# A hybrid decoder layer on eight cores: the first four tiles projected by weight block, with the gate weights in other buffers

**Profile.** How to read it: one execution, slowest core, us unless ns; L and a number is a source line. 1 busy time by engine, 2 the same in 40 slices (tenths; PEclk the granted TensorE clock), 3 DMA queues, 4 the chain that set the end, 5 groups by cost and what they waited for, 6 DMA issues and landing times.

```text
span 705.3 us, 14047 instructions; the slowest of 8 cores (700.6 to 705.3 us)
## 1 busy us (share of the span) xinstructions
PE 613.7 (87%) x4180; PEld 306.4 (43%) x4180; DVE 521.2 (74%) x1409; ACT 347.1 (49%) x561; POOL 336.9 (48%) x220
## 2 busy tenths in 40 slices
PE   0145786899999999999999899999999999999963
PEld 0122343444545554554454444444545454555431
DVE  1001276966987998899996569986988898889986
ACT  0030242755654665454566555745744674445441
POOL 4001032553644564566666026643644564456654
PEclk9998798999999999999999989999999999999995
DMA  8999997592644244436538766462453223323222
GB/s 164 195 179 177 180 231 217 148 259 59 197 103 97 83 113 97 97 87 197 177 87 194 261 183 199 124 191 83 140 159 97 83 83 83 83 83 84 76 83 105
DMA packets 67562, 97.68 MB, mean 138 GB/s; under 512 B 44032, under 2 KB 49408, under 8 KB 64928
## 3 DMA queue, kind: packets, MB, share of 16 engines
q1 hardware_dynamic: 60688, 81.58, 41.3%
q0 software_dynamic: 6800, 15.21, 13.7%
HBM read 79.99 MB, written 24.38 MB: 148 GB/s over the span
## 4 chain that ended last, share of the span: by engine, by line
PE 67%; another core or an unknown queue 10%; DVE 7%; DMA 5%; issue 4%; ACT 3%; SPq 1%; POOL 1%; DVEq 0%; POOLq 0%; ACTq 0%
PE ps L314 35%; PE ps L361 13%; PE ps L331 8%; DMA xt<-wout 4%; PE ps L387 2%; PE ps L349 2%; PE ps L471 1%; PE ps L422 1%; DMA xT_s<-srT 1%; ACT qaT L636 1%; PE ps L483 1%; PE ps L425 1%; PE ps L484 1%; DMA srs<-sld 1%
## 5 line engine op out<-in xcount | busy, mean ns | idle before, releaser
L361 PE MATMUL ps<-wog,mixT 128*128 128x512 bf16 x528 | 123.4, 388 | 7.2 <-DVE gS L1003 5.5
L1055 POOL TENSOR_TENSOR ot<-ot,lnw_bc 128x1024 f32<-128x1024 f32 x32 | 75.2, 2350 | 109.6 <-ACT ot L682 107.7
L1076 POOL TENSOR_TENSOR qkr<-rA,rB 128x1024 bf16<-128x1024 f32 x33 | 83.2, 2522 | 33.8 <-DVE rB L817 29.2
L361 PEld LDWEIGHTS ps<-wog,mixT 128*128 128x128 bf16 x528 | 52.1, 99 | 72.4 <-issue 13.4
L1063 POOL TENSOR_TENSOR scr<-scr,smalls_s 128x1 f32<-128x1 f32 x33 | 21.3, 647 | 126.8 <-DVE scr L880 126.8
L1057 POOL TENSOR_TENSOR ot<-ot,lnb_bc 128x1024 f32<-128x1024 f32 x32 | 75.7, 2366 | 5.2 <-DVE scr L839 0.4
L674 ACT ACTIVATE mixed<-rc,scr 128x128 bf16<-128x128 f32 x132 | 42.3, 391 | 59.6 <-POOL scr L1069 59.6
L918 DVE TENSOR_TENSOR Pr<-ps,maskR_s 128x512 bf16<-128x512 f32 x33 | 22.8, 691 | 63.7 <-PE ps L377 63.7
L314 PE MATMUL ps<-wsb_vr,hT 128*128 128x512 bf16 x264 | 65.0, 390 | 5.1 <-DMA wsb_vr<-w_vr 5.1
L314 PE MATMUL ps<-wsb_ga,hT 128*128 128x512 bf16 x264 | 64.0, 386 | 2.4 <-DMA wsb_ga<-w_ga 2.1
L314 PE MATMUL ps<-wsb_gr,hT 128*128 128x512 bf16 x264 | 63.2, 383 | 2.7 <-DMA wsb_gr<-w_gr 2.7
(11 more groups left out here) (153 smaller groups left out, 1116.2 us busy)
## 6 DMA issues: line engine op xcount, KB each, us to landing
xT_s<-xT SPq DMA_DIRECT2D x8, 2048.0 KB, 11.1
xt<-xp SPq DMA_DIRECT2D x32, 512.0 KB, 4.5
yp<-ot SPq DMA_DIRECT2D x31, 512.0 KB, 2.7
tabt<-tabs SPq DMA_DIRECT2D x33, 128.0 KB, 4.3
wog<-wada POOLq DMA_DIRECT2D x2, 1024.0 KB, 16.6
sld<-wada POOLq DMA_DIRECT2D x2, 1024.0 KB, 42.0
cch<-wada POOLq DMA_DIRECT2D x2, 1024.0 KB, 49.0
sld<-srT SPq DMA_DIRECT2D x8, 256.0 KB, 5.7
```

The lines of the kernel that those rows point to most:

```text
L361: ins = e.matmul(bank(2 + nh), mixT[:, kc, :], wog[:, kc, nh * 512:(nh + 1) * 512], start=kc == 0, stop=kc == 7)
L1055: e.tensor_tensor(o, o, lnw_bc[:], ALU.mult).then_inc(p_lnw, 1)
L1076: e.tensor_tensor(qkr[:].rearrange("p h d -> p (h d)"), rA[:], rB[:], ALU.add).then_inc(p_qk, 1)
```

**Starting point.**

| what | before |
|---|---|
| time, median of 3 runs (lowest to highest) | 707.84 us (707.74 to 709.5) |
| the profiled execution: its time / span of the slowest core | 706.85 us / 705.3 us |
| spans of the eight cores | 700.6 to 705.3 us |
| mean granted TensorE clock of the cores | 0.966 to 0.976 |
| busy in the span: PE / DVE / ACT / POOL | 613.7 (87%) / 521.2 (74%) / 347.1 (49%) / 336.9 (48%) us |

**Task.**

```python
def _front(x, c, w_ada, b_ada, w_in):
    cond = jax.nn.silu(c) @ w_ada + b_ada                 # (1024 -> 3072)
    shift, scale, gate = jnp.split(cond, 3, axis=-1)
    h = x * (1.0 + scale[:, None, :]) + shift[:, None, :]
    z = h @ w_in                                          # 3328 columns
    q_a, k_a, v_a, g_a, q_r, k_r, v_r, g_r = jnp.split(z, SPLIT_POINTS, axis=-1)
    return (q_a, k_a, v_a, g_a, q_r, k_r, v_r, g_r), gate

def _back(x, gate, o_a, g_a, o_r, g_r, gn_w, w_out, ln_w, ln_b):
    # o_r is normalised over each head and scaled by gn_w
    mixed = jnp.concatenate([o_a * jax.nn.silu(g_a), o_r * jax.nn.silu(g_r)], axis=-1)
    y = mixed @ w_out
    r = ALPHA * x + gate[:, None, :] * y
    # LayerNorm over the row with ln_w, ln_b

# prompt, per sequence of 2048 rows: front, sliding-window attention over 128 keys with sinks (o_a),
# rotation of q_r and k_r, chunkwise retention over chunks of 128 rows carrying a state (o_r), back
# sample rows: the same with cached keys, values and a cached state
```

**Change tried.** The prologue projects the first four tiles instead of one: each block of input weights is applied to all four before the next block. Their results go to eight banks in pairs and then to buffers of their own (`sld`, `cch`, `tg`, `gS`, `rc` are used as such). Units 0, 1 and 2 no longer project the tile that follows. The blocks of w_ada are used in the order 0, 2, 1, 3, the first half of the modulation starts after two of them, and twelve matmuls whose result is not used stand ahead of the first projections. The gate weights load into `lnw_bc`, `lnb_bc`, `rA` and `rB` instead of `sld` and `cch`. The second group's modulation and chunks move from slots 2 and 3 to slots 0 and 1, its x is loaded earlier, the fold of the group-norm weight into w_out moves to the end of unit 1, the output projection of tile 0 to the end of unit 1, and its gating and row statistics to unit 2. The core of the diff:

```diff
+    early = [sld[:].rearrange("p a b -> p (a b)").bitcast(BF16), cch[:]]
+    early_qkr = [early[0][:, k * 1024:(k + 1) * 1024].rearrange("p (h d) -> p h d", h=8) for k in range(3)]
+    early_vr = [early[0][:, 3072:3584], early[0][:, 3584:4096], early[1][:, 0:512]]
+    early_vr = [v.rearrange("p (h d) -> p h d", h=4) for v in early_vr]
+    early_sg = [early[1][:, 512 + k * 1024:1536 + k * 1024] for k in range(2)]
...
+    gate_w = [[b[:].bitcast(BF16).rearrange("p (c n) -> p c n", c=4) for b in pair] for pair in ((lnw_bc, lnb_bc), (rA, rB))]
...
-    TSLOT.update({2: [(1, 0), (1, 1)], 3: [(1, 2), (1, 3), (1, 4)]})
+    TSLOT.update({0: [(1, 0), (1, 1)], 1: [(1, 2), (1, 3), (1, 4)]})
...
-    HSLOT = {2: [(1, 0, 8)], 3: [(2, 0, 4)], 4: [(2, 4, 8)], 7: [(3, 0, 4)], 8: [(3, 4, 8)], 15: [(5, 0, 3), (5, 3, 5), (5, 5, 8)],
+    HSLOT = {0: [(1, 0, 8)], 3: [(2, 0, 4)], 4: [(2, 4, 8)], 7: [(3, 0, 4)], 8: [(3, 4, 8)], 15: [(5, 0, 3), (5, 3, 5), (5, 5, 8)],
...
+    E_TILES = 4
+    E_PAIR = [6, 4, 2, 0]
+
+    def tab_of(u):
+        return rc[:].rearrange("p h d -> p (h d)")[:, (u - 2) * 256:(u - 1) * 256] if 2 <= u < E_TILES else tabt[:, u % 2, :]
+
+    def rot_of(u):
+        return (tg[:], gS[:]) if u in (1, 3) else (rA[:], rB[:])
+
+    def qkr_of(u):
+        return early_qkr[u - 1] if 0 < u < E_TILES else qkr[:]
+
+    def vr_of(u):
+        return early_vr[u - 1] if 0 < u < E_TILES else vr_b[:]
+
+    def sg_of(u):
+        return early_sg[u - 2] if 2 <= u < E_TILES else sg[:, u % 2, :]
...
-                e.wait_ge(d_wa[4 + nh], 16)
+                e.wait_ge(d_wa[4 + nh], 32)
                 for kc in range(8):
-                    ins = e.matmul(bank(2 + nh), scG[:, kc, :], stage[2 + nh][:, kc, :], start=kc == 0, stop=kc == 7)
+                    ins = e.matmul(bank(2 + nh), scG[:, kc, :], gate_w[nh][kc // 4][:, kc % 4, :], start=kc == 0, stop=kc == 7)
...
-        for g in range(4):
+        for g in (0, 2, 1, 3):
...
+        e.wait_ge(v_scG, 1)
+        for k in range(12):
+            e.matmul(bank(4), scG[:, 0, :], scG[:, 0:4, :], start=True, stop=True)
+        e.wait_ge(a_hT, 2)
         e.wait_ge(d_wi["q"], 16)
+        e.wait_ge(v_cond, 4)
         for c in range(4):
-            project_T(0, c, 4 + c)
+            project_T(0, c, 1 + 2 * c)
         e.wait_ge(d_wi["ka"], 16)
         e.wait_ge(a_T, 1)
-        project_T(0, 4, 4)
-        e.wait_ge(v_cond, 4)
+        project_T(0, 4, 1)
         e.wait_ge(d_wi["qr"], 16)
-        project(0, 0, "qr", None)
+        for t in range(E_TILES):
+            project(t, E_PAIR[t], "qr", None)
         e.wait_ge(d_wi["kr"], 16)
-        project(0, 1, "kr", t_zqk)
+        for t in range(E_TILES):
+            e.wait_ge(a_T, 5 if E_PAIR[t] == 0 else 1 + E_PAIR[t] // 2)
+            project(t, E_PAIR[t] + 1, "kr", t_zqk)
         e.wait_ge(d_wi["vr"], 16)
-        e.wait_ge(a_T, 4)
-        project(0, 7, "vr", t_zvr)
+        for t in range(E_TILES):
+            e.wait_ge(v_rot, at(t))
+            project(t, E_PAIR[t], "vr", t_zvr)
+        e.wait_ge(d_c1, 80)
+        qk_transposes(0, E_PAIR[0] + 1)
+        e.wait_ge(d_wi["va"], 16)
+        for t in range(E_TILES):
+            for kc in range(8):
+                ins = e.matmul(bank(1, t * 128, (t + 1) * 128), h_src(t, kc), wsb["va"][:, kc, :], start=kc == 0, stop=kc == 7)
+            ins.then_inc(t_zva, 1)
         e.wait_ge(d_wi["ga"], 16)
-        project(0, 2, "ga", None)
+        for t in range(E_TILES):
+            e.wait_ge(a_vr, at(t))
+            project(t, E_PAIR[t], "ga", t_zga)
         e.wait_ge(d_wi["gr"], 16)
-        project(0, 3, "gr", t_zg)
-        e.wait_ge(d_c1, 80)
-        qk_transposes(0)
-        e.wait_ge(d_wi["va"], 16)
-        project(0, 1, "va", t_zva)
+        for t in range(E_TILES):
+            if t == 0:
+                e.wait_ge(a_qkrT, 1)
+            if t == 3:
+                e.wait_ge(a_va, 4)
+            project(t, E_PAIR[t] + 1, "gr", t_zg)
...
+            pro = E_TILES <= u + 1 < U
...
-                if nxt:
+                if pro:
                     project(u + 1, 0, "qr", None)
...
-                if nxt:
+                if pro:
                     e.wait_ge(a_va, at(u))
                     project(u + 1, 1, "kr", t_zqk)
...
                 if u == 1:
-                    e.wait_ge(v_sg, at(u))
                     gate_columns()
...
+                if pro:
                     project(u + 1, 7, "vr", t_zvr)
-                e.wait_ge(v_sg, at(u))
-                if u == 1:
-                    e.wait_ge(v_g0, 1)
-                    e.wait_ge(v_g1, 1)
-                    e.wait_ge(v_gS, 1)
+                e.wait_ge(v_sg, max(at(u), E_TILES))
                 if u == U - 1:
                     e.wait_ge(d_mt, 16 * u)
                     out_half(0).then_inc(t_y0, 1)
                     attend(u, n)
                     out_half(1).then_inc(t_y, 1)
                 else:
-                    if u > 0:
+                    if u > 1:
+                        if u == 2:
+                            e.wait_ge(v_gy0, 1)
+                            e.wait_ge(v_gy, 1)
                         out_projection(u - 1)
...
                     if u in TSLOT:
                         qk_transposes(u + 1)
-                    if u > 0:
+                    if pro:
                         e.wait_ge(v_gy0, u)
-                    project(u + 1, 2, "ga", None)
+                        project(u + 1, 2, "ga", None)
                     if u not in TSLOT:
                         qk_transposes(u + 1)
-                    if u > 0:
+                    if pro:
                         e.wait_ge(v_gy, u)
-                    project(u + 1, 3, "gr", t_zg)
+                        project(u + 1, 3, "gr", t_zg)
                     chunk_in_four(u)
                     chunk_in_seven(u, 2)
-                    project(u + 1, 1, "va", t_zva)
+                    if u == 1:
+                        e.wait_ge(v_g0, 1)
+                        e.wait_ge(v_g1, 1)
+                        e.wait_ge(v_gS, 1)
+                        out_projection(0)
+                    if pro:
+                        project(u + 1, 1, "va", t_zva)
...
+        e.wait_ge(v_cond, 2)
+        modulate(0, 0, 4)
         e.wait_ge(v_cond, 4)
-        modulate(0, 0, 8)
+        modulate(0, 4, 8)
         for c in range(5):
-            evacuate_T(0, c, 4 + c % 4)
-        evacuate_vr(0)
-        tanh_gates(0)
-        evacuate_qkrT(0)
-        evacuate_va(0)
+            evacuate_T(0, c, 1 + 2 * (c % 4))
+        for t in range(E_TILES):
+            evacuate_vr(t, E_PAIR[t])
+        evacuate_qkrT(0, E_PAIR[0] + 1)
+        e.wait_ge(t_zva, E_TILES)
+        for t in range(E_TILES):
+            evacuate_va(t, t * 128)
+        for t in range(E_TILES):
+            e.wait_ge(t_zga, at(t))
+            if t == 0:
+                e.wait_ge(p_qk, E_TILES)
+            else:
+                e.wait_ge(v_sga, t)
+            e.activation(out=tg[:, 0:512], in_=bank(E_PAIR[t]), func=AF.Tanh, scale=0.5).then_inc(a_tga, 1)
+        for t in range(E_TILES):
+            e.wait_ge(t_zg, at(t))
+            if t > 0:
+                e.wait_ge(v_sg, t)
+            e.activation(out=tg[:, 512:1024], in_=bank(E_PAIR[t] + 1), func=AF.Tanh, scale=0.5).then_inc(a_tg, 1)
...
-                if u == 1:
-                    fold_group_weight()
...
+                if E_TILES <= u + 1 < U:
                     evacuate_vr(u + 1)
-                if u == 2:
+                if u == 0:
                     modulate(1, 0, 8)
                 if u in SPREAD:
                     modulate(*HSLOT[u][0])
                 scale_groups(u)
...
+                    if E_TILES <= u + 1:
+                        tanh_gates(u + 1)
                     for index, (g, c) in enumerate(todo[1:]):
                         evacuate_T(g, c, 4 if index == 0 else 7)
-                    evacuate_va(u + 1)
+                    if E_TILES <= u + 1:
+                        evacuate_va(u + 1)
+                    if u == 1:
+                        fold_group_weight()
+                    if u == 2:
+                        scale_out(0)
...
+            if u >= 2:
+                e.wait_ge(p_qk, u if u >= E_TILES else u - 1)
+            cc = tab_of(u)[:, 0:128].unsqueeze(1).broadcast_to([P, 8, 128])
+            e.tensor_tensor(rot_of(u)[0].rearrange("p (h d) -> p h d", h=8), banks(bk).rearrange("p (h d) -> p h d", h=8), cc, ALU.mult)
...
+        for t in range(E_TILES):
+            rotate_cos(t, E_PAIR[t])
+            rotate_sin(t, E_PAIR[t])
+        for t in range(E_TILES):
+            e.wait_ge(a_tga, at(t))
+            e.scalar_tensor_tensor(sg_of(t)[:, 0:512], tg[:, 0:512], 1.0, bank(E_PAIR[t]), ALU.add, ALU.mult).then_inc(v_sga, 1)
+        for t in range(E_TILES):
+            e.wait_ge(a_tg, at(t))
+            e.scalar_tensor_tensor(sg_of(t)[:, 512:1024], tg[:, 512:1024], 1.0, bank(E_PAIR[t] + 1), ALU.add,
```

(125 more changed lines are left out.)

89 lines of the change are left out of this document (43 added, 46 removed).

**Outcome.** The kernel now needs 1.8% more time.

The changed kernel took 721.73 us (median of 4 runs, 720.03 to 722.29), the kernel before 708.53 us in the runs beside it. The ratio is 1.0181 with a 95% interval of 1.0163 to 1.0198: slower by 13 us, or 1.8%. Some executions of every kernel here show a lower clock on the cores of one die and take longer; ratios use none of them, and where all executions of the kernel before beside a run were of that kind, no ratio is given.

The account below looks back on a forecast made before the run. Weight loads bound the start to about 79 us, then four-tile blocks on the matrix engine. Unit 0 starts 9 us later, but unit 4 near 161 instead of 169: 707.8 - 8, about 699.5 us, between 690.5 and 705.5.

Parts of the forecast that it names:

- the start of unit 4 at 161 us: After units 0 to 3: unit 4 starts near 161 us instead of 169, a gain of 8 us.
- The weight loads bound the start and the matrix engine has room there; four tiles make it the limit: Prologue: a block lands every 6 us, the matrix engine used under 2; four tiles take about 7 us per block.
- The prologue ends at 93 us: Prologue: from 56 us the matrix engine needs about 37 us, so unit 0 starts near 93 instead of 84.
- Unit 0, about 15 us: Unit 0: second group's modulation before its chunks, about 15 us, to 108.
- Unit 2, about 15: Unit 2: two tiles' gating and row statistics on the vector engine, about 15 us.
- Unit 1, about 23 us: Unit 1: chunks, gate columns, three gate additions, four folds of 1.15 us before tile 0's output projection; about 23, to 131.
- Unit 3, 14 to 16 us: Unit 3, just ahead of unit 4: about 14 to 16 us.
- The gain stays to the end, as the matrix engine is busy nearly throughout: From unit 4 on: matrix engine busy nearly throughout, so the 8 us gain should stay, giving about 699.5 us.
- The way to a slower time that was named: Four-tile blocks at low clock, fold and gate additions late: units 0 to 2 give back everything, about 711 us; slower 0.08.

**Why the prediction was wrong.**

The forecast was 699.5 us, 8 us faster; the kernel took 721.7 against 708.5 us, 13 us slower, ratio 1.0181 (1.0163 to 1.0198).

**The main cause.** The forecast let the prologue grow by 9 us and units 0 to 3 shrink by 17 (85 to 68 us). The prologue grew by 13.7 us (unit 0 starts at 99.4 instead of 85.7 us, medians over the cores), and the units shrank by 2.9 only (83.3 to 80.4). Two things kept them from shrinking, each shown by a run. First, the work that was taken out of units 0 to 2 was worth little there: in the kernel before, with seven eighths of tile 1 to 3's products left out (24 us of the matrix engine) and nothing else changed, the time fell by 4.6 us only (ratio 0.9935, 0.9899 to 0.9972). Second, the change placed the fold of the group-norm weight into w_out last in unit 1, directly ahead of the output projection that needs it: moved up again, the changed kernel takes 712.4 us, 9.3 less. That is the largest single cost that was found. With it mended, units 0 to 3 are 10.7 us shorter than in the kernel before (72.6 us), but unit 0 starts 14.0 us later, and the ratio is still 1.0053 (1.0032 to 1.0075). So the prologue costs more than the units give back even then.

The prologue's 13.7 us are half the products and half not: with the same 24 us of products left out there, unit 0 still starts 7.0 us later than in the kernel before, and the kernel takes 715.1 us, 6.6 less than the changed one.

**Step by step.** The prediction put the start of unit 4 at 161 us as a sum; it was 179.8. The 18.8 us are 6.4 in the prologue, 1.3, 3.7 and 1.2 in units 0 to 2, and 6.2 in unit 3.

- *The weight loads bound the start and the matrix engine has room there; four tiles make it the limit*: held. Blocks of 7.07 us run back to back in qr and kr, and in ga and gr.
- *The prologue ends at 93 us* (37 us from 56): mis-sized. It ended at 99.4, and on the slowest core qr began at 55.6 and unit 0 at 100.6, 45 us. The sum took only the products. The trace shows what it left out: the vr block takes a bank only when its tile has been rotated, the fourth tile's rotation waited for its table, and the engine waited for the rotation and then ran at the lower clock. On this core the 8 us beyond 37 are 5.3 us of waits for rotations (0.96 and 4.36), 1.6 us for eight products at the lower clock, and 0.9 us of transposes.

```profile
77.63 1.23 DVE L888 TENSOR_TENSOR tg<-ps,rc 128x1024 f32<-128x1024 f32 x1 [3.82 <-DMA rc<-tabs]
...
80.19 3.57 PE L346 MATMUL ps<-wsb_vr,hT 128*128 128x512 bf16 x8 [4.36 <-DVE gS L896]
```

  (Timeline of the changed kernel; in brackets what ended the idle time and its length.) With the tables asked for ahead of x, the stretch from the first projections to unit 0 was 3.6 us shorter (49.5 against 53.1 us, medians over the cores), but x landed 20 us later on the slowest core and the kernel took 724.5 us; with the tables behind x the small constants came late instead (726.0 us). So this wait carries about 3.6 us of the prologue; how the rest of the 7 us that stay without the added products is made up is not settled.
- *Unit 0, about 15 us*: 16.3. *Unit 2, about 15*: 16.2. Near enough. The modulation and two tiles' gating were named as what fills these units, and the matrix engine waited for them (5.70 and 5.26 us); that the products behind the waits run at the lower clock was not in the numbers.
- *Unit 1, about 23 us*: 26.7. The fold was in the sum at its own 4.6 us, but not the output projection behind it at 6.36 us instead of 3.62, which it takes with the wait gone. With the fold moved up the unit takes 19.1 us.
- *Unit 3, 14 to 16 us*: 21.2, the largest miss in one unit, and only half a us shorter than in the kernel before (21.7). The prediction put two tiles' gating and row statistics into unit 2; but tile 1's residual and row statistics on the vector engine, and the row norms of both tiles on GpSimd, fall in unit 3. The vector engine is busy 19.93 us of it (15.50 in the kernel before) and GpSimd 16.11 (9.85), each on its slowest core (us, length, then PE, PEld, DVE, ACT, POOL busy, granted clock, DMA share, GB/s; the kernel before first):

```profile
146.91:168.60 21.69, 20.71 (x135) 10.15 (x133) 15.50 (x42) 12.41 (x21) 9.85 (x6) 1.00 0.92 163
...
160.56:181.72 21.16, 16.21 (x108) 7.79 (x109) 19.93 (x49) 10.95 (x17) 16.11 (x8) 1.00 0.68 169
```

  The chain that ended last shows one thread from tile 1's residual through tile 3's state, statistics and tile 4's rotation to GpSimd and the transposes, with nothing of the matrix engine between. GpSimd began the rotation's sum at 176.3, although both its operands were ready at 173.7: it was first at a row norm, until 174.9, and then at the group statistics.

```profile
161.24 1.14 DVE ot L947
162.48 1.30 DVE scr L953 x2
...
167.69 0.87 DVE Sst L1075 x4
168.56 0.81 DVE scr L908 x4
...
171.32 1.05 DVE rA L888
...
176.33 2.34 POOL qkr L1169
...
178.91 0.61 PE ps L381 x8
```

- *The gain stays to the end, as the matrix engine is busy nearly throughout*: the loss stayed. Unit 4 starts 10.8 us late, the sample unit adds 2.2 us, which may be scatter, as no edit aimed at it and it takes 37.4 to 43.2 us from core to core in the two kernels together.

**The way to a slower time that was named** (a low clock while the four-tile blocks run, the fold and the gate additions later than put, about 711 us) was right in the fold, and about half of the way from 699.5 to 721.7. The clock was not low in the four-tile blocks: four of them took 7.07 us each, as at 2.4 GHz, and only the last eight products of the vr block 3.57. It was low in units 0 to 2, behind waits, and that has a price of its own. Twenty unused products in each of the waits of units 0 and 2 took the changed kernel to 713.9 us, 7.8 less, of which 4.0 are there by the start of unit 4. In the changed kernel's windows the granted clock was 0.74 from 100 to 120 us and 0.74 from 140 to 160 (0.83 and 0.97 before), a mix of the two levels of 1.2 and 2.4 GHz, low behind stretches in which the engine had waited. The Trainium skill, "TensorE: Matmul & The Clock Gate", section "What's actually happening", says that the throttled state is the default and that activity releases it. By that rule, taking products out of a stretch that waits anyway makes the rest of its products slower; the trace agrees, with 6.16 us for 16 products behind a 5.3 us wait and 3.62 us once the wait was filled.

**A rival that fell.** That the second group's chunks in slots 0 and 1 keep these units long: back in slots 2 and 3, units 0 and 1 were 11.6 us shorter, units 2 and 3 were 11.9 us longer, and the time was 721.1 us.

**What to carry to other kernels.**

Before moving an engine's work out of a stretch, price it there by leaving the work out: 24 us of products were worth 4.6 us. The matrix engine was busy for 79% of units 0 and 1 and 90% of unit 2 on the slowest core of the kernel before, which says little of what a product costs there. When a chain is reordered, look for the one-time work (here four scalings of weights, 4.3 us) that ends up directly ahead of what waits for it, and count the products behind each new wait at the lower clock.

**What the runs showed of the hardware that was not expected.**

A small load ahead of a large one on the queue that SyncE feeds kept it back by far more than its bytes, while GpSimd's queue moved 5.6 of 8.0 MB in the first 46 us: 0.5 MB of tables ahead of 2 MB of x moved x's landing from 22.8 to 42.9 us after its issue. The Trainium skill, "DMA: Bandwidth & Descriptors", section "Queues, rings and completion order", says that each DMA engine takes turns between the queues that have work, a packet at a time. In those 46 us GpSimd's queue moved 853 packets with 5.56 MB and the other 1131 with 2.46 MB. That fits a queue of small packets moving slowly beside one of large packets, but no run here counts the turns.

Forty products that compute nothing, put into waits, made an eight-core kernel 7.8 us faster. 4.0 us of it are there by unit 4; 2.5 us lie in the sample unit, where they may be scatter between executions.
